# The first expert loads of a streaming encoder step: one more home, W_out by column halves, another order around the first gather

### What is the reference?

```python
x = x + mixed @ w_out                        # 1024 x 1024
h = rmsnorm(x, norm2_g)
logits = h @ w_router + b_router             # 32 experts
top_val, top_idx = top_k(logits, 4)
gates = softmax(top_val)
# for every expert e, over the tokens that chose it:
gu = h_e @ w_gate_up[e] + b_gate_up[e]       # 1024 x 2048, 8 MB an expert
g, u = minimum(gu[:, :1024], 7), clip(gu[:, 1024:], -7, 7)
a = g * sigmoid(1.702 * g) * (u + 1)
y_e = a @ w_down[e] + b_down[e]              # 1024 x 1024, 4 MB an expert
x = x + sum over a token's experts of gate * y_e
```

### What does the change do?

A tenth load of the first group gets a home (`opener`), over memory of the activations (`gu`, `tg`, `tu`) that the first pair has not filled yet; it takes load 4 and comes last in the order of the first ten. `W_out` is stored and multiplied by column halves, so that load 7 waits for one half of its product. The third tile's second norm moves from GpSimd to a VectorE product (`xg`) and a ScalarE scaling. The turns of x stand inside `W_out` tiles, the turns of the biases stand before and behind the first ranks, and the ranks of the third tile stand before the second half of the early gather. The biases' own load moves behind the first `mixed_out`. Of the very last down weights, loads 20 and 21 are split into halves as 22 and 23 were.

```diff
--- before.py
+++ after.py
@@ -57,7 +57,10 @@
 STREAM = [(b, j, a) for b in range(2) for j in range(6) for a in range(2)]
 GU_STEPS = 4
 LAST_BANKS = (6, 7, 0, 1, 2, 3)
-LAST_SPLIT = (18, 19, 22, 23)
+LAST_SPLIT = (18, 19, 20, 21, 22, 23)
+
+HOMES = (0, 1, 2, 3, 8, 4, 5, 6, 7, 9)
+PREFETCH = len(HOMES)
 
 C_ID, C_US, C_IO, C_END = 0, 128, 256, 320
 
@@ -201,13 +204,15 @@
 
         sq2 = at("sq2", 88, [P, D])
         g2row = at("g2row", 92, [P, D])
-        rt = at("rt", 120, [P, 8, NT * E])
-        bgn = at("bgn", 100, [E, 2 * FF])
+        rt = at("rt", 137.5, [P, 8, NT * E])
+        bgn = at("bgn", 112, [E, 2 * FF])
+        xg = at("xg", 128, [P, D])
 
         near = at("near", 0, [P, 6, SCOL])
-        xT = at("xT", 96, [P, KC, 2 * SLOTS])
-        gu = at("gu", 100, [P, 2 * FF])
-        h2 = at("h2", 108, [P, NT, D])
+        h2 = at("h2", 96, [P, NT, D])
+        xT = at("xT", 108, [P, KC, 2 * SLOTS])
+        opener = at("opener", 112, [P, SCOL])
+        gu = at("gu", 112, [P, 2 * FF])
         tg = at("tg", 120, [P, KC, 2 * SLOTS])
         tu = at("tu", 124, [P, KC, 2 * SLOTS])
         aT = at("aT", 128, [P, KC, 2 * SLOTS])
...
@@ -307,11 +312,11 @@
 
         def place(k, first):
 
-            return k if first and k <= DEPTH else (k - 1) % DEPTH
+            return HOMES[k] if first and k < PREFETCH else (k - PREFETCH) % DEPTH
 
         def last_of(k, part):
 
-            return 4 * (k // 20) + 2 * part + k % 2
+            return 4 * ((k - 18) // 2) + 2 * part + k % 2
 
         def slot_of(k, first):
 
@@ -319,7 +324,9 @@
             if q in (4, 6, 7):
                 r = (4, 6, 7).index(q)
                 return ring[:, 2 * r:2 * r + 2, :].rearrange("p a n -> p (a n)")
-            return near[:, q if q < 4 else 4 + q // 8, :]
+            if q == DEPTH:
+                return opener[:, :]
+            return near[:, {5: 4, DEPTH + 1: 5}.get(q, q), :]
 
         def half_head(h):
             return h // 2, 64 * (h % 2)
@@ -403,7 +410,8 @@
             fill_branch(WBA_U, "w_branch_attn")
             src = I["w_out"][0].rearrange("(p c) n -> p c n", c=KC)
             for q in range(4):
-                fill(WO_U + q, src[:, 2 * q:2 * q + 2, :], UCOL)
+                n, h = divmod(q, 2)
+                fill(WO_U + q, src[:, 4 * h:4 * h + 4, 512 * n:512 * n + 512], UCOL)
 
             gu_t, dn_t = I["w_gate_up"].tensor, I["w_down"].tensor
 
@@ -427,27 +435,33 @@
 
             sp.wait_ge(mix_ready, 2 * NT)
             sp.wait_ge(out_sem_a, 64)
-            for k in range(DEPTH + 1):
-                if k == 4:
-                    sp.wait_ge(ba_done, 2 * NT)
-                if k == 5:
-                    sp.wait_ge(mixt_turned, 2 * NT)
-                if k == 6:
-                    sp.wait_ge(res_done, 2 * NT)
-                if k == 8:
-                    sp.wait_ge(route_done, 2)
-                    sp.wait_ge(sumsq2, NT)
-                    sp.wait_ge(h2_ready, NT)
+            for k in (0, 1, 2, 3):
                 load(k, 0, True)
+            sp.wait_ge(ba_done, 2 * NT)
+            load(5, 0, True)
+            sp.wait_ge(mixt_turned, 2 * NT)
+            load(6, 0, True)
+            sp.wait_ge(res_done, NT)
+            load(7, 0, True)
+            sp.wait_ge(res_done, 2 * NT)
+            load(8, 0, True)
+            sp.wait_ge(route_done, 2)
+            sp.wait_ge(sumsq2, NT)
+            sp.wait_ge(gained, 1)
+            load(9, 0, True)
+            sp.wait_ge(route_done, NT)
+            sp.wait_ge(bgu_turned, 1)
+            load(4, 0, True)
             for part in range(2):
                 if part == 0:
                     sp.wait_ge(row_used, 1)
                 else:
                     sp.wait_ge(unit_used, 2)
-                for k in (DEPTH + 1, DEPTH + 2):
+                for k in (PREFETCH, PREFETCH + 1):
                     load_part(k, 0, True, part, slot_in[place(k, True)])
-            for k in range(DEPTH + 3, LOADS):
-                sp.wait_ge(unit_used, k - DEPTH if k <= 2 * DEPTH else k - DEPTH + 1)
+            for k in range(PREFETCH + 2, LOADS):
+                before = HOMES.index(k - PREFETCH) if k < PREFETCH + DEPTH else k - DEPTH
+                sp.wait_ge(unit_used, before + 1)
                 load(k, 0, True)
             sp.wait_ge(route_ready, 1)
             turns = turns_of(sp)
@@ -542,11 +556,6 @@
             pool.wait_ge(win_ready, 3)
             G.tensor_tensor(ext2[:, 2, 15:W], ext1[:, 3, 15:W], ext1[:, 3, 7:W - 8], ALU.add).then_inc(win_ready, 1)
 
-            pool.wait_ge(g2_in, 16)
-            pool.wait_ge(scaled_out, 1)
-            G.tensor_tensor(h2[:, 2, :].rearrange("p (c q) -> p q c", c=KC), sq2[:, :].rearrange("p (q c) -> p q c", c=KC),
-                            g2row[:, :].rearrange("p (q c) -> p q c", c=KC), ALU.mult).then_inc(h2_ready, 1)
-
 
 
         @block.scalar
@@ -723,7 +732,6 @@
             act.wait_ge(pool_done, NG)
             act.wait_ge(att_ready, 6)
             act.dma_start(g2row[:], bass.AP(I["norm2_g"].tensor, 0, [[0, P], [1, D]])).then_inc(g2_in, 16)
-            act.dma_start(bgn[:], I["b_gate_up"][0]).then_inc(bgu_in, 16)
             for t in range(NT):
                 act.dma_start(y[E * t:E * t + E, :], I["b_down"][0]).then_inc(bdn_in, 16)
 
...
@@ -747,8 +755,10 @@
                 A.activation(x1T[t][:, 0:4, :], bank[X1_BANKS[t]][:, :].rearrange("p (c q) -> p c q", c=4),
                              ACT.Copy).then_inc(x1t_a, 1)
 
-            for t in range(NT):
-                mixed_out(t)
+            mixed_out(0)
+            act.dma_start(bgn[:], I["b_gate_up"][0]).then_inc(bgu_in, 16)
+            mixed_out(1)
+            mixed_out(2)
             second_sum(0)
             x1_out(0)
             second_sum(1)
@@ -756,8 +766,9 @@
             second_sum(2)
             x1_out(2)
             act.wait_ge(rs2_ready, 1)
-            act.wait_ge(sumsq2, NT)
-            A.activation(sq2[:], x[:, 2, :], ACT.Copy, scale=rsx2[:, 2:3]).then_inc(scaled_out, 1)
+            act.wait_ge(gained, 1)
+            A.activation(h2[:, 2, :].rearrange("p (c q) -> p q c", c=KC), xg[:, :].rearrange("p (q c) -> p q c", c=KC),
+                         ACT.Copy, scale=rsx2[:, 2:3]).then_inc(h2_ready, 1)
             A.activation(table, eps, ACT.Exp)
             def choice_exp(t):
 
@@ -1028,14 +1039,14 @@
             def second_norm(t):
 
                 dve.wait_ge(rms2, t + 1)
-                dve.wait_ge(x1_ready, 2 * (t + 1))
+                dve.wait_ge(x1_ready, NT + 1 + t)
                 step(V.reciprocal(rsx2[:, t:t + 1], rsx2[:, t:t + 1]))
                 V.scalar_tensor_tensor(h2[:, t, :].rearrange("p (c q) -> p q c", c=KC), x[:, t, :].rearrange("p (q c) -> p q c", c=KC),
                                        rsx2[:, t:t + 1], g2row[:, :].rearrange("p (q c) -> p q c", c=KC), ALU.mult, ALU.mult).then_inc(h2_ready, 1)
 
             def add_out(m):
 
-                t, n = divmod(m, 2)
+                n, t = divmod(m, NT)
                 dve.wait_ge(res_done, m + 1)
                 V.tensor_tensor(x[:, t, 512 * n:512 * n + 512], x[:, t, 512 * n:512 * n + 512], bank[WO_BANKS[m]][:, :],
                                 ALU.add).then_inc(x1_ready, 1)
@@ -1048,12 +1059,14 @@
             dve.wait_ge(g2_in, 16)
             for m in range(4):
                 add_out(m)
+            x1_out(0)
             second_norm(0)
-            x1_out(0)
             add_out(4)
+            x1_out(1)
             second_norm(1)
-            x1_out(1)
             add_out(5)
+            dve.wait_ge(x1_ready, 2 * NT)
+            V.tensor_tensor(xg[:], x[:, 2, :], g2row[:], ALU.mult).then_inc(gained, 1)
             x1_out(2)
             dve.wait_ge(rms2, NT)
             V.reciprocal(rsx2[:, 2:3], rsx2[:, 2:3]).then_inc(rs2_ready, 1)
@@ -1506,22 +1519,23 @@
             turn_mixed(1)
             branch_att(5)
 
-            def out_tile(m):
-
-                t, n = divmod(m, 2)
+            def out_tile(m, c0=0, c1=KC):
+
+                n, t = divmod(m, NT)
                 pe.wait_ge(mixt_ready, (2, 4, 6)[t])
                 pe.wait_ge(mix_ready, min(m + 3, 2 * NT))
-                for c in range(KC):
-                    if m == 0 and c % 2 == 0:
-                        unit_wait(pe, WO_U + c // 2)
-                    o = (c % 2) * D + 512 * n
+                for c in range(c0, c1):
+                    u = WO_U + 2 * n + c // 4
+                    if t == 0 and c % 4 == 0:
+                        unit_wait(pe, u)
                     last = T.matmul(bank[WO_BANKS[m]][:, :], mixT[:, c, t * P:(t + 1) * P],
-                                    ring[:, (WO_U + c // 2) % RING, o:o + 512], start=(c == 0), stop=(c == KC - 1))
-                last.then_inc(res_done, 1)
+                                    ring[:, u % RING, 512 * (c % 4):512 * (c % 4) + 512], start=(c == 0), stop=(c == KC - 1))
+                if c1 == KC:
+                    last.then_inc(res_done, 1)
 
```

(43 more changed lines are left out.)

### What did one profiled run look like?

One profiled execution on the slowest core, in us unless ns is written; L12 is line 12 of the kernel. 1 busy time (PEld: TensorE's weight loads), 2 busy tenths in 40 slices (PEclk: granted clock), 3 DMA queues, 4 the chain that ended last, 5 costly groups with the idle time before them and its releaser, 6 DMA issues.

```text
span 1265.9 us, 14166 instructions
## 1 busy us (share of the span) xinstructions
PE 1227.5 (97%) x5758; PEld 558.7 (44%) x5758; DVE 332.6 (26%) x606; ACT 175.6 (14%) x357; POOL 45.8 (4%) x46
## 2 busy tenths in 40 slices
PE   9999999999999999999999999999999999999998
PEld 5455556445643434344343434343444434343433
DVE  0396131122341212123221212121232212121213
ACT  3213332001210101010010101010100101010101
POOL 2040410000000000000000000000000000000000
PEclk9999999999899999999999999999999999999999
DMA  8563535346698999999999999999999999999995
GB/s 293 115 170 124 117 110 199 108 170 291 262 407 367 419 427 428 427 428 429 429 428 428 429 428 430 428 429 428 429 429 428 429 429 428 429 429 427 428 427 226
DMA packets 47998, 445.60 MB, mean 352 GB/s; under 512 B 5555, under 2 KB 7363, under 8 KB 22078
## 3 DMA queue, kind: packets, MB, share of 16 engines
q1 hardware_dynamic: 44606, 438.45, 83.5%
q0 software_dynamic: 2208, 5.08, 2.4%
q10 hardware_dynamic: 1152, 1.61, 0.4%
HBM read 439.90 MB, written 5.22 MB: 352 GB/s over the span
## 4 chain that ended last, share of the span: by engine, by line
PE 77%; DMA 20%; DVE 1%; issue 1%; SPq 0%; ACT 0%; PEldq 0%; ACTq 0%; DVEq 0%
PE bank L1668 21%; PE bank L1714 18%; PE bank L1254 14%; DMA ring<-in_w_gate_up 11%; DMA near<-in_w_gate_up 9%; PE bank L1576 7%; PE bank L1518 3%; PE bank L1471 3%; PE bank L1645 3%; PE bank L1639 3%; PE bank L1723 1%; PE bank L1736 0%; DMA g<-in_norm_g 0%; PE bank L1368 0%; SPq L426 0%
## 5 line engine op out<-in xcount | busy, mean ns | idle before, releaser
L1668 PE MATMUL bank<-near,xT 128*64 128x512 f32 x1280 | 449.4, 602 | 19.8 <-DMA near<-in_w_gate_up 10.4
L1668 PE MATMUL bank<-ring,xT 128*64 128x512 f32 x768 | 333.4, 597 | 7.5 <-PE bank L1714 4.7
L1668 PEld LDWEIGHTS bank<-near,xT 128*64 128x64 f32 x1280 | 137.6, 138 | 231.8 <-issue 229.8
L1714 PE MATMUL bank<-near,aT 128*64 128x512 f32 x656 | 228.3, 598 | 1.8 <-DVE aT L1196 1.8
L1254 PE MATMUL bank<-ring,hT 128*128 128x512 f32 (+1 forms) x432 | 181.6, 577 | 0.4 <-DVE hT L844 0.4
L1132 DVE TENSOR_TENSOR x<-x,bank 128x512 f32<-128x512 f32 x102 | 69.7, 688 | 361.7 <-PE bank L1639 360.5
L1714 PE MATMUL bank<-ring,aT 128*64 128x512 f32 x368 | 164.5, 600 | 0.0
L1668 PEld LDWEIGHTS bank<-ring,xT 128*64 128x64 f32 x768 | 100.4, 137 | 86.5 <-issue 84.1
L1254 PEld LDWEIGHTS bank<-ring,hT 128*128 128x128 f32 x432 | 80.7, 190 | 90.5 <-issue 85.5
L1714 PEld LDWEIGHTS bank<-near,aT 128*64 128x64 f32 x656 | 68.8, 137 | 106.9 <-issue 103.9
L797 ACT ACTIVATE gu<-bank 128x512 f32<-128x512 f32 x48 | 28.7, 597 | 538.0 <-PE bank L1668 538.0
(11 more groups left out here) (258 smaller groups left out, 656.6 us busy)
## 6 DMA issues: line engine op xcount, KB each, us to landing
near<-in_w_gate_up SPq DMA_DIRECT2D x78, 2048.0 KB, 24.0
ring<-in_w_gate_up SPq DMA_DIRECT2D x48, 2048.0 KB, 25.0
near<-in_w_down SPq DMA_DIRECT2D x38, 2048.0 KB, 23.8
ring<-in_w_down SPq DMA_DIRECT2D x22, 2048.0 KB, 26.0
ring<-in_w_in SPq DMA_DIRECT2D x16, 1024.0 KB, 9.4
near<-in_w_down SPq DMA_DIRECT2D x6, 1024.0 KB, 9.3
ring<-in_w_out SPq DMA_DIRECT2D x4, 1024.0 KB, 6.7
near<-in_w_gate_up SPq DMA_DIRECT2D x4, 1024.0 KB, 23.1
```

Source lines behind the costliest of these rows:

```text
L1668: last = T.matmul(bank[n][64 * a:64 * a + 64, :], xT[:, w, 64 * a:64 * a + 64], slot_of(k + a, first)[:, 2 * FF * r + 512 * n:2 * FF * r + ...
L1714: last = T.matmul(bank[4 + n][64 * a:64 * a + 64, :], aT[:, 4 * h + c, 64 * a:64 * a + 64], slot_of(k + a, first)[:, D * c + 512 * n:D * c ...
```

### How fast was the old version?

| what | value |
|---|---|
| median of 3 runs | 1270.71 us (1269.69 to 1271.16) |
| the profiled execution's own time, and its span | 1268.36 us, 1265.9 us |
| TensorE busy, share of the span | 1227.5 us, 97% |
| DMA rate, mean over the span | 352 GB/s |
| DMA rate in the 40 equal slices, from slice 15 to slice 39 | 427 to 430 GB/s |
| DMA share from 311 to 318 us | 0.00 |
| TensorE idle for a transfer in the gate and up product (L1668): into `near`, into `ring` | 10.4 us in 4 waits, 6.1 us in 5 |
| TensorE idle for VectorE's `aT` in the last down product (L1714) | 1.8 us |
| chain of waits: end of the last `W_out` product, start of the first expert | 319.72 us, 337.16 us |
| chain of waits: start of the second pair's gate and up product | 392.64 us |
| VectorE's routing step of line 1087, for tiles 0 and 1 together, and for tile 2 | 2.20 us, 0.15 us |
| GpSimd's product of the third tile (L547) | 2.38 us, from 323.79 us |

### Faster or slower?

About level: a run takes 0.19% less time than it did.

The changed kernel takes 1266.63 us (median of 19 runs, 1263.88 to 1269.49), the kernel before, beside it, 1269.69 us (median of 19, 1266.16 to 1271.52). The ratio is 0.9981, with a 95% interval of 0.9972 to 0.9989: 2.4 us of 1269.69, with 1.4 to 3.6 us in the interval. The profiled execution after took 1268.00 us (span 1265.8), the one before 1268.36 us (span 1265.9). So the two traces that lie side by side differ by far less than the medians: 1268.00 us is the sixth slowest of the changed kernel's 19 runs. The first thing to read is where the two agree.

The account below looks back on a forecast made before the run. It took the end as the first pair's down projection plus a gapless DMA stream; earlier selection, filled waits and a held clock summed to 1.5 to 4 us off, likeliest 3.2, giving 1267.5 us, range 1265.0 to 1270.2.

Parts of the forecast that it names:

- the transfers bind from 394 us on: From about 394 us nearly to the end, DMA runs full at 427 to 430 GB/s; the first pair's down projection frees memory.
- the lead of one or two loads: Ahead of 392 us: loads moved forward by the tenth home and W_out's column halves only lengthen the DMA pause, worth 0.
- splitting the last down weights: At the last down weights: splitting them is worth 0, because TensorE waits for VectorE there.
- TensorE's waits are filled by bias turns: In the routing: bias turns fill TensorE's two waits of 0.75 and 0.78 us, gaining 1.5 us.
- the selection comes 2 us earlier: In the routing: without GpSimd's 2.38 us multiply, a VectorE step of 2.20 us shortens, so selection comes 2 us earlier.
- a way to a slower kernel: VectorE's added product or finer W_out pieces delay routing, clock falls longer, first pair 2 us later: 1272.7 us; slower 0.06.
- if the clock holds, 2.2 us more go: At the 24 gather matmuls, 4.88 us at clock 0.73 against 2.68: a held clock saves some 2.2 us.
- a wait for the third tile's ranks: Set against the clock's gain of some 2.2 us: a wait of up to 1 us for the third tile's ranks.
- likeliest gain of 3.2 us: Likeliest value of the summed gain of 1.5 to 4 us, which the DMA stream carries to the end.

### Why was the prediction right in the time and wrong in three of its terms?

The measured outcome is 2.4 us off by the ratio (0.9981, 0.9972 to 0.9989). Its main cause is that GpSimd no longer holds up the choice of experts, so that TensorE comes to the first expert sooner. With GpSimd's product of the third tile's norm put back, in place of VectorE's product and ScalarE's scaling, and all the rest of the change kept, the kernel took 1269.39 us, ratio 1.0007 (0.9998 to 1.0016): nothing of the gain was left. While GpSimd multiplied (2.36 us), a VectorE step on two columns took 2.18 us in place of 0.17, and TensorE waited 1.67 us for the choice; from the end of the last `W_out` tile to the gather 9.73 us passed in place of 7.70. The Trainium skill's page "SBUF — State Buffer", section "Who interferes with whom", says that VectorE and GpSimd share a pair of ports under an exclusive lock, and that a `tensor_scalar`, which this step is, can need that pair and then waits for the whole of the other's instruction. The trace agrees: the step, begun 0.21 us after GpSimd's, ended with it (327.32 and 327.29 us). Two other parts count. The halves of the last down weights add about 1 us (1.1 us alone on the kernel before), and the new order of the `W_out` tiles takes 1.0 us away.

The prediction's points, one by one:

- That the transfers bind from 394 us on, so that the end is the end of the first pair's down product plus the stream of transfers: right as far as the stream goes. From the second pair's start to the end of the last gate wait 778.9 to 779.8 us pass in all eight traces, whether that start lies at 390.25 or at 394.99 us. Behind it, though, 90.8 to 93.8 us follow in which the clock and the last loads still decide. (The 392.64 us that it gives for the end of the down product is the start of the next product, 0.4 us later.)
- That the lead of one or two loads, which start earlier than before, melts: right as far as the traces reach. The DMA is 0.48 busy from 390 to 394 us, 0.54 before, and 0.28 from 382 to 386 us, 0.80 before. With the lead taken away the kernel took 1267.11 us, ratio 0.9988 (0.9979 to 0.9997), and its stream 779.55 us in place of 779.56. A part of up to a microsecond in the timed runs can't be ruled out.
- That splitting the last down weights is worth 0, since TensorE waits for VectorE there: this step failed. The split alone on the kernel before gave 1267.52 us, ratio 0.9991 (0.9982 to 1.0000), some 1.1 us; the changed kernel without it gave 0.9998 (0.9988 to 1.0008). The trace that the prediction read was of an execution in which TensorE came late to the last down product, after a gate product of 7.93 us at a fallen clock; then VectorE's aT (the activations that this product multiplies) is the last to come. Where the gate product takes 6.23 us, TensorE and aT come 1.7 us sooner, and whole loads 20 and 21 are what TensorE waits for: 3.19 us, in place of 1.83 for aT, in a kernel that kept of the change mainly the part between the last `W_out` tile and the first expert. One trace showed one of two limits that lie within 2 us of each other.
- That TensorE's waits are filled by bias turns (transposes of the expert biases), 1.5 us, and that the selection comes 2 us earlier: right between the last `W_out` tile and the gather, 9.44 us before and 7.70 us after. No run has GpSimd's product gone and the old order of the turns, so the order's own share is not shown; with the new order and GpSimd's product this stretch was no shorter than before (9.73 us). The sum left out what the column halves of `W_out` cost; the prediction had them only as a way to a slower kernel. They bring the third token tile's product forward, TensorE waits 0.73 us until ScalarE has written that tile's input (`mixT`), and the `W_out` stage takes 46.63 in place of 45.63 us. With the old order of tiles back the stage took 45.63 us again, and the kernel 1265.76 us, ratio 0.9973 (0.9964 to 0.9983), the lowest ratio of all. This 1.0 us and 0.5 us more in the gather are why the first expert starts only 0.22 us earlier in the trace, and not 1.5 to 4.
- That, if the clock holds, 2.2 us more go, less a wait for the third tile's ranks: the clock did not hold, and the wait did not come. The granted clock was 0.71 from 329 to 337 us, a mean between 1.2 and 2.4 GHz, after a stretch in which TensorE was busy nearly without a gap (5.94 of the 6 us from 323 us on), with small turns and router products. The page "TensorE: Matmul & The Clock Gate" of the Trainium skill, section "What's actually happening", says that the clock follows how busy the engine has been; the trace shows no idle stretch to go with this fall. The gather took 8.50 us, 8.00 before. In the traces of the other kernels with the same order of turns and without GpSimd's product it took 7.48 to 8.68 us, so how far the clock falls there differs from one trace to the next.

That the time still came out near the forecast (1266.63 us, forecast 1267.5) is in part luck. Its likeliest gain of 3.2 us needed most of the 2.2 us from the clock, which gave none in the trace, and it had no cost for `W_out`, which took 1.0 us; what made up for them was a gain of about 1 us from the halves, which it had at 0, and whatever the traced execution does not show. An estimate from the traces: `W_out` and the stretch behind it up to the gather, which follow the code, took 55.07 us before and 54.33 us after, 0.74 us less; with the 1.1 us of the halves alone that makes 1.8 of the 2.4 us. The part between the last `W_out` tile and the first expert alone, with lead, tile order and split as before, gave 0.9991 (0.9981 to 1.0000), and the split alone 0.9991 (0.9982 to 1.0000): together 2.3 us, near the whole, though each of the two intervals is over 2 us wide.

What stays open: the trace of the changed kernel is only 0.1 us shorter in span than that of before, while the timed runs are 2.4 us apart. A part goes with the clock. Of the timed runs of the kernel before whose clock is listed, 2 of 54 had a mean granted clock of 0.994 or more, of the changed kernel 7 of 19; these 7 had a median of 1266.16 us, the other 12 of 1267.9. With the split alone it was 6 of 11 runs; with only the part between the last `W_out` tile and the first expert, with the lead taken away and with the old tile order 5 of 11 each; with whole loads 20 and 21 and with GpSimd's product put back only 1 of 11 each. Which part of the change makes the higher clock more frequent is not settled by these counts, nor is the split's share more closely than between 0 and 2.3 us.

### What carries over to other kernels?

Where a stream of loads is bound by the memory that it refills, more room ahead of it may only move its pause, as it did here; look for the event that frees the room, and shorten the way to that. Ahead of a reordering of tiles, see which producer the tile moved forward waits for: the order by column halves freed memory early and cost 1.0 us on the critical engine. A wait for one releaser doesn't show how far behind it the next one is; compare landing times before calling a transfer free. And where the clock alone moves one execution by as much as the change, take a cause from timed runs with the part put back, and only the mechanism from a trace.

### What did the runs show of the hardware?

A VectorE instruction on a 128x2 operand took 2.18 to 2.20 us beside a GpSimd product of 128x1024, and 0.17 us without it. In the trace of the changed kernel TensorE's granted clock was 0.82 and 0.71 in the two windows from 323 to 337 us, in which the engine was busy 13.94 of 14 us, with router products, turns and gathers of small matmuls; from 318 to 323 us, busy without a gap too, it was 1.00. The last down product took 7.09 us where the clock held (with the lead of the loads taken away) and 8.78 us where it fell (the changed kernel, granted clock 0.81 from 1241 to 1250 us), with the same code there: 1.7 us, near the size of the whole effect.
